# Mixture-of-experts block results: one store of 32 whole rows per block in place of four column stores per four blocks

**Profiler page.** The page is one execution under the profiler, slowest core; times in us unless marked ns, Lnnn a source line. Parts: engine busy times, 40 slices in busy tenths (PEclk is TensorE's granted clock), DMA queues, the critical chain, the costliest instruction groups (busy, mean ns, idle before and its releaser), DMA issues. The chain is left out here.

```text
span 1812.2 us, 46889 instructions
## 1 busy us (share of the span) xinstructions
PE 1569.8 (87%) x19385; PEld 1084.0 (60%) x19385; DVE 969.2 (53%) x1772; ACT 644.4 (36%) x1639; POOL 199.6 (11%) x269
## 2 busy tenths in 40 slices
PE   5799989999878899869999799729999999996757
PEld 3588866789767888746666455415555555553322
DVE  5798643421054566478888466650404435455636
ACT  4545321121244545346667344212222222221212
POOL 0000000000153453140000000000000000000030
PEclk8899999999978999979999999859999999998979
DMA  8323325531243442130110233175366579999966
GB/s 344 116 70 105 96 83 187 178 133 34 82 121 90 131 128 89 57 132 24 36 47 12 97 131 140 64 278 217 129 247 257 204 288 368 387 396 397 380 218 251
DMA packets 150616, 305.68 MB, mean 169 GB/s; under 512 B 10655, under 2 KB 53103, under 8 KB 147059
## 3 DMA queue, kind: packets, MB, share of 16 engines
q1 hardware_dynamic: 128530, 245.33, 37.8%
q0 software_dynamic: 10336, 46.67, 7.2%
q10 hardware_dynamic: 11520, 10.49, 1.9%
HBM read 256.79 MB, written 45.66 MB: 167 GB/s over the span
## 5 line engine op out<-in xcount | busy, mean ns | idle before, releaser
L2590 PE MATMUL psum<-now_hidden,i_xm 128*32 128x256 f32 x4992 | 309.6, 389 | 26.7 <-DVE now_hidden L2696 25.1
L2590 PEld LDWEIGHTS psum<-now_hidden,i_xm 128*32 128x32 f32 x4992 | 150.8, 111 | 148.9 <-DVE now_hidden L2696 31.5
L2606 PE MATMUL psum<-now_down,i_hT 128*32 128x256 f32 x2464 | 148.9, 382 | 15.0 <-DVE now_down L2695 15.0
L2696 DVE COPY now_hidden<-raw_hidden 128x1024 f32 (+1 forms) x176 | 108.8, 690 | 81.7 <-PE psum L2590 34.9
L2708 DVE TENSOR_TENSOR i_h<-i_silu,psum 128x128 f32<-128x128 f32 x78 | 22.1, 284 | 216.8 <-ACT i_silu L2645 216.8
L2606 PEld LDWEIGHTS psum<-now_down,i_hT 128*32 128x32 f32 x2464 | 79.4, 111 | 71.9 <-DVE now_down L2695 20.4
L2224 PE MATMUL psum<-w_out,g_yT 128*128 128x512 f32 x256 | 115.1, 604 | 8.2 <-ACT g_yT L1787 4.3
L1900 PE MATMUL psum<-dkT,f_qT 64*128 64x512 f32 (+1 forms) x384 | 90.9, 580 | 22.2 <-ACT f_E L1951 19.6
L2695 DVE TENSOR_TENSOR now_down<-raw_down,rep_g 128x1024 f32<-128x1024 f32 x88 | 101.8, 1218 | 9.0 <-PE psum L2606 9.0
L121 PE MATMUL psum<-hT_head,wm_head 128*128 128x512 f32 (+1 forms) x256 | 96.8, 378 | 11.2 <-DVE hT_rest L410 6.9
L1951 ACT ACTIVATE f_E<-psum,f_mx 128x1280 f32<-128x1280 f32 (+2 forms) x96 | 92.1, 969 | 15.0 <-DVE f_mx L2006 15.0
(11 more groups left out here) (356 smaller groups left out, 2895.5 us busy)
## 6 DMA issues: line engine op xcount, KB each, us to landing
raw_hidden<-in_w_gate SPq DMA_DIRECT2D x22, 2048.0 KB, 12.5
raw_hidden<-in_w_up SPq DMA_DIRECT2D x22, 2048.0 KB, 21.2
raw_down<-in_w_down SPq DMA_DIRECT2D x22, 2048.0 KB, 20.4
wa_late<-in_w_ada POOLq DMA_DIRECT2D x16, 1024.0 KB, 5.6
yb<-i_y ACTq DMA_DIRECT2D x80, 128.0 KB, 6.9
wa<-in_w_ada SPq DMA_DIRECT2D x8, 1024.0 KB, 13.5
wt<-in_w_in SPq DMA_DIRECT2D x4, 2048.0 KB, 8.5
wm<-in_w_in SPq DMA_DIRECT2D x12, 512.0 KB, 4.2
```

What stands on the lines that cost most here:

```text
L2590: last = nc.tensor.matmul(hidden_bank(s)[j * SUB:(j + 1) * SUB, :], xm[u][:, k, s * SUB:(s + 1) * SUB], now["hidden"][:, :, k, j * P:(j + ...
L2606: last = nc.tensor.matmul(down_bank(s)[j * SUB:(j + 1) * SUB, :], hT[s % 2][:, k * SUB:(k + 1) * SUB], now["down"][:, k, j * WIDE:(j + 1) ...
L2696: return nc.vector.tensor_copy(now[n][:, :, k, :], src)
```

**Old kernel.**

| what | value |
|---|---|
| median time | 1810.23 us |
| profiled execution, its own time | 1813.98 us |
| its span | 1812.2 us, granted TensorE clock 0.938 |
| TensorE / VectorE / ScalarE busy | 87% / 53% / 36% |
| `yb<-i_y`, stores of ScalarE | 80 of 128 KB; queue q10: 11520 packets, 10.49 MB, 1.9% of 16 engines' span |
| `yb<-i_nothing`, zeros of SyncE | 4 of 512 KB |
| weights of an expert, each of three | 2048 KB, 22 loads each, landing after 12.5 to 21.2 us |
| slices 37 and 38 of 40 (1631 to 1722 us) | PE 6 and 7 tenths, DMA 9 and 9 tenths busy |
| `now_hidden` (VectorE, L2696), waits for `raw_hidden` | 31.3 us in 4 waits, the longest 14.0 us |

**Computes.**

```python
def routed_experts(t, expert, gate, w_gate, w_up, w_down):
    # assignments sorted by expert into blocks, each block owned by one expert
    ...
    def block_ffn(args):
        xb, e = args
        return (jax.nn.silu(xb @ w_gate[e]) * (xb @ w_up[e])) @ w_down[e]

    yb = lax.map(block_ffn, (buf.reshape(n_blocks, EXPERT_BLOCK, d), block_e))
    y = yb.reshape(n_blocks * EXPERT_BLOCK, d)[dest] * g_s[:, None]
    return jnp.zeros((n_tok, d), y.dtype).at[tok_s].add(y)
```

**Patch.** ScalarE stores each block as soon as it has copied it, with one DMA from all 128 partitions to the 32 whole rows of the block, and waits for its own copy in every block. Each of the eight slots of `i_y` gets a semaphore of its own. The unused blocks of the last quad, which were stored along with it, are now filled with zeros by SyncE.

```diff
-    stored = [m.sem(f"i_stored{u}") for u in U2]
+    stored = [[m.sem(f"i_stored{u}_{s}") for s in range(SUBS)] for u in U2]
...
-    ybt = d["yb"].rearrange("(q s p) (j n) -> q j p s n", s=SUBS, p=SUB, j=SUBS)
+    ybt = d["yb"].rearrange("(b p) (j n) -> b j p n", p=SUB, j=SUBS)
+    ybb = d["yb"].rearrange("(b p) n -> b p n", p=SUB)
...
+            nb = sp.value_load(plan[0:1, PLAN_BLOCKS:], min_val=LOW * SUBS, max_val=BLOCKS)
...
-            sp.wait_ge(nothing_stored, 16 * (QUADS - LOW))
+            with sp.Fori(0, SUBS - 1) as j:
+                with sp.If(nb < nq * SUBS - j):
+                    sp.dma_start(flat(one(ybb, nq * SUBS - 1 - j)), nothing[0:SUB, :]).then_inc(nothing_stored, 16)
+                with sp.If(nq * SUBS - j < nb + 1):
+                    sp.sem_inc(nothing_stored, 16)
+            sp.wait_ge(nothing_stored, 16 * (QUADS - LOW + SUBS - 1))
...
             def keep_y(b, i, u, s):
                 act.wait_ge(used["down"], b * KE + KE)
-                if s == 0:
-                    act.wait_ge(stored[u], 16 * SUBS * i)
+                if i:
+                    act.wait_ge(stored[u][s], 16 * i)
...
                 keep_y(b, i, u, s)
-                if q >= LOW or s == SUBS - 1:
-                    act.wait_ge(y_kept, b + 1)
-
-            def store(q, i, u):
-                for j in range(SUBS):
-                    act.dma_start(ybt[q, j], yo[u][j * SUB:(j + 1) * SUB, :, :]).then_inc(stored[u], 16)
+                act.wait_ge(y_kept, b + 1)
+                act.dma_start(ybt[b], yo[u][:, s, :]).then_inc(stored[u][s], 16)
...
-            nq = (blocks(act, block=body, end=store) + (SUBS - 1)) >> 2
-            act.wait_ge(stored[0], ((nq + 1) >> 1) * (16 * SUBS))
-            act.wait_ge(stored[1], (nq >> 1) * (16 * SUBS))
+            nb = blocks(act, block=body)
+            for n in range(2 * SUBS):
+                act.wait_ge(stored[n // SUBS][n % SUBS], ((nb + (2 * SUBS - 1 - n)) >> 3) * 16)
             act.sem_inc(all_stored, 1)
```

**Outcome.** The edit cost 1.5% of the run time.

The kernel became slower: 1837.65 us in place of 1810.26 us, a ratio of 1.0153 with a 95% interval of 1.0138 to 1.0168, or 27.4 us. The profiled execution took 1836.44 us (before: 1813.98 us), with a span of 1834.6 us.

What follows compares the result with a forecast made beforehand. TensorE was taken to set the pace where the change acts, with slack on ScalarE. From 1810.2 us, 1.5 to 2.8 us came off at the stage's end, nothing earlier: predicted 1807.7 us, range 1804 to 1811 us.

Steps and rivals of the forecast that it cites:

- the failed step: In the 76 blocks ahead of the last: no effect expected, since bytes, 1 KB packets and number of 128 KB transfers stay.
- The stretch: 1631 to 1722 us: stores every block delay weight loads 0.43 us in some 14 blocks, giving 1814 us; slower chance 0.12.
- ScalarE's slack: After each block: one store issue, about 0.5 us, fits ScalarE's 1.82 us idle gap before copying the next hidden block.
- The gain at the end: After the last block: one issue replacing four saves some 1.5 us, and less queueing of the last transfer up to 1.3.

**Why the prediction was wrong.**

- **The main cause, which the prediction did not see.** It held that "the bytes, the 1 KB packets and the number of 128 KB transfers stay as they were" and so expected nothing from the blocks ahead of the last. This is the failed step. What changed is how a transfer is spread: 132 packets a store in place of 144, so 4 packets beyond its 128 pieces in place of 16, which is read as 4 DMA engines in place of 16 (4 is the outermost count of the new store's DRAM side, 32 was that of the old). A store of 128 KB then keeps each of those four busy for 32 KB, 1.34 us at 24.5 GB/s, where an even spread takes 0.33 us from each (estimates from 392 GB/s over 16 engines). Weight loads that use all 16 engines end with the slowest: the median landing of the two loads of hidden weights went from 12.5 and 21.2 us to 20.2 and 25.7 us, and TensorE stood idle 27.9 us longer ahead of the products that need them. With one edit, the store's destination named as 128 pieces of 1 KB with all else kept (16 packets beyond the data), the kernel took 1809.36 us instead of 1837.65; with the destination walked as eight groups outermost (8 packets beyond the data), 1819.29 us.
- **The stretch was right, its size was not.** The prediction's way to a slower kernel was that stores in every block delay the weight loads where the DMA engines are full, which it took to be 1631 to 1722 us: 0.43 us in each of some 14 blocks, to 1814 us. The delay does lie where they are full: the rate from 1530 to 1700 us fell from 392 to 335 GB/s, and from 1410 to 1470 us nothing changed. But the cause is not the cadence: four stores in every block, each spread over 16 engines, took 1811.43 us, and the kernel before 1810.86 in the same comparison. And by the estimate above it costs 1.34 - 0.33 = 1.0 us a store; the 28.6 us that the stage grew are then about 28 stores. From 1510 to 1755 us the changed kernel issued 30, so about twice as many stores counted as were taken.
- **ScalarE's slack was right.** One issue in every block takes 0.55 us and delays nothing; in all 77 blocks the next copy still waits for TensorE.
- **The gain at the end did not come.** 1.5 to 2.8 us were expected from one issue in place of four behind the last block. With one well-spread store per block (destination named as 128 pieces) the issue is over 0.76 us after the last copy began, as its timeline shows, and the next stage still starts 7.90 us after that copy's end (1739.09 less 1731.19), against 8.04 us before:

```profile
1730.81 0.38 ACT L2662 ACTIVATE i_y<-psum 128x256 f32<-128x256 f32 x1 [1.45 <-PE psum L2613]
1731.23 0.34 ACTq L2672 DMA_DIRECT2D yb<-i_y  x1
1739.09 1.28 ACT L2843 ACT_TABLE_LOAD   x1 [7.89 <-PEq L2863]
```

The prediction put the four issues on the path because they come last on ScalarE; that the start of the next stage follows from them was not shown by any row. In the kernel before, the last packets of these four stores came at 1744.5 us, 1.6 us ahead of the next stage's first work at 1746.13; in a kernel that keeps four stores behind every fourth block, but each with 4 outermost, they came until 1.5 us ahead of it, and that gap was 11.04 us long. With one well-spread store no packet of it came in the last 6 us, and the gap was still 7.90 us. That suggests that late stores put off the next stage; but an earlier end of the stores gained next to nothing here, and what else sets the 7.7 to 8.2 us in the other kernels was not tried. That this last kernel's 1809.36 us lies near the predicted 1807.7 is therefore no support for the gain at the end.

**What to carry to other kernels.**

Write a DMA so that its outermost count, on both sides, is a multiple of 16 (32 and 128 lost nothing here, 8 cost 8.4 us and 4 cost 27.4 us): the order of dimensions in an access pattern decides how many engines work, and equal bytes, equal pieces of data and equal calls do not make equal transfers. Check it in the trace by packets per DMA: those beyond the data's pieces count the engines. A narrow transfer, one on few engines, was harmless here where the DMA engines had room (248 and 257 GB/s from 1410 to 1470 us); where they were full, it held back the wide transfers beside it (392 down to 335 GB/s), so look first at the stretch with the highest rate.

**What the runs showed of the hardware.**

- The packets beyond the data follow the outermost count: 4, 8, 32 and 128 outermost gave 4, 8, 16 and 16 of them. Read as engines, they fit the rates: 335, 374, 392 and 391 GB/s where the DMA engines are full.
- Narrow stores in a burst also stop the engine that issues them: four in a row (4 outermost) at the end of four blocks took up to 8.09 us of ScalarE's time, where wide ones (32 outermost) took 3.18 us at most, and TensorE waited 27.5 us for the work that ScalarE did late. Behind the last block, where no weight loads ran, the same four took 2.29 us. Spread over the blocks, one at a time, such stores took 0.55 us each (the median; the longest 1.15 us).
- The next stage started 11.04 us after the last block's copy where the last store's packets came until 1.5 us ahead of that start, and 7.90 us after it where they had ended over 6 us ahead. What ties the two together was not tried.
